# GLU matmuls read their moving operand with a stride of four tokens, and the VectorE pass behind them becomes contiguous

## The diff under test

The eight matmuls of a bank read the 512 tokens of their moving operand in another order: the first 128 columns are tokens 0, 4, 8, ..., the next 128 are tokens 1, 5, 9, ..., so that consecutive columns lie 8 bytes apart in SBUF (bf16) in place of 2. Each PSUM bank, and with it `sg`, then holds the four planes one behind the other. The GLU pass on DVE reads bank and `sg` contiguously in place of with a stride of four float32. What is written to `u_fm`, its layout and all counts of instructions, bytes and semaphores stay as they were. The GLU of the 32 halo tokens (`halo`, `halo_glu`) is untouched.

```diff
@@ def glu(qq, i), on DVE
-            e.scalar_tensor_tensor(out=u_fm[P % 2][:, :, :], in0=g.PS[2 * (P % 2) + 1][:, :].rearrange("p (t f) -> p f t", f=4),
-                                   scalar=bga[:, i:i + 1], in1=sg[:, :].rearrange("p (t f) -> p f t", f=4), op0=ALU.add,
+            e.scalar_tensor_tensor(out=u_fm[P % 2][:, :, :], in0=g.PS[2 * (P % 2) + 1][:, :].rearrange("p (f t) -> p f t", f=4),
+                                   scalar=bga[:, i:i + 1], in1=sg[:, :].rearrange("p (f t) -> p f t", f=4), op0=ALU.add,
                                    op1=ALU.mult).then_inc(u_ok, 1)
@@ def half(qq, i, W, bank, first, ld, sem), on TensorE
             for k in range(8):
-                ins = e.matmul(g.PS[bank][:, :], lhsT=W[:, k, i * 128:(i + 1) * 128], rhs=g.hT[:, qq, k, :], start=(k == 0), stop=(k == 7))
+                ins = e.matmul(g.PS[bank][:, :], lhsT=W[:, k, i * 128:(i + 1) * 128], rhs=g.hT[:, qq, k, :].rearrange("p (t f) -> p f t", f=4), start=(k == 0), stop=(k == 7))
             ins.then_inc(sem, 1)
```

## What the kernel has to compute

```python
proj = jnp.einsum('bld,de->ble', h, w_in[i])          # h: LayerNorm of x, 1024 channels
xs, z, bm, cm, dt_raw, glu, cgate = jnp.split(proj, SPLITS, axis=-1)
...                                                    # Mamba-2 group -> y_ssm
glu = glu + b_glu[i]                                   # 2048 channels: 1024 'a', 1024 'b'
u = glu[..., :D_CONF] * jax.nn.sigmoid(glu[..., D_CONF:])
u = causal_depthwise_conv(u, conf_conv_w[i], conf_conv_b[i])     # width 31
u = jax.nn.silu(layer_norm(u, conf_ln_g[i], conf_ln_b[i]))
y_conf = u * jax.nn.silu(cgate)
mix = jnp.concatenate([y_ssm, y_conf], axis=-1)
...                                                    # output projection, LayerNorms, gate
```

## Baseline

| what | value |
|---|---|
| time, median of 3 runs (lowest to highest) | 1332.52 us (1328.26 to 1370.34) |
| the profiled execution's own time | 1331.85 us |
| its span on the slowest core (all cores) | 1330.2 us (1315.6 to 1330.2) |
| TensorE busy, span | 955.9 us, 72% |
| DVE busy, span | 768.8 us, 58% |
| 655 to 740 us (prologue, then the first half of quarter 0): TensorE, DVE busy of 85 us | 58.69, 54.46 us; granted clock 0.81 |
| 740 to 790 us (second half of a quarter): TensorE, DVE busy of 50 us | 38.24, 29.63 us; granted clock 0.93 |
| 840 to 885 us (first half of a quarter, for the most part): TensorE, DVE busy of 45 us | 41.41, 19.66 us; granted clock 1.00 |
| GLU matmuls (line 1504), 639 to 928 us | 512 matmuls, granted clock 0.76 to 1.00 |

### One profiled run, no edit

How to read it: one execution, slowest core, us unless ns; L and a number is a source line. 1 busy time by engine, 2 the same in 40 slices (tenths; PEclk the granted TensorE clock), 3 DMA queues, 4 the chain that set the end, 5 groups by cost and what they waited for, 6 DMA issues and landing times. The chain is left out here.

```text
span 1330.2 us, 20095 instructions; the slowest of 8 cores (1315.6 to 1330.2 us)
## 1 busy us (share of the span) xinstructions
PE 955.9 (72%) x6152; PEld 487.2 (37%) x6250; DVE 768.8 (58%) x1452; ACT 482.3 (36%) x660; POOL 545.0 (41%) x520
## 2 busy tenths in 40 slices
PE   2686898877887878753476787987655777878853
PEld 1343444323433433332234454463522233333321
DVE  3657865356556576543492545545433477777773
ACT  3455444244444444432110261615153233333231
POOL 5432610013554345476560140405142345666655
PEclk9898999979999998965687898998876899999976
DMA  9673100000000000091713111110904922221001
GB/s 214 153 140 99 45 20 2 2 4 1 20 18 5 17 18 19 3 127 32 148 22 51 30 34 32 30 35 12 136 13 147 207 66 80 80 79 48 33 32 63
DMA packets 102975, 77.07 MB, mean 58 GB/s; under 512 B 60822, under 2 KB 91798, under 8 KB 102872
## 3 DMA queue, kind: packets, MB, share of 16 engines
q1 hardware_dynamic: 76248, 56.30, 15.4%
q0 software_dynamic: 25472, 19.43, 11.0%
q10 hardware_dynamic: 1152, 0.06, 0.1%
HBM read 78.17 MB, written 17.04 MB: 72 GB/s over the span
## 5 line engine op out<-in xcount | busy, mean ns | idle before, releaser
L906 PE MATMUL bank<-hT_s,W_s 128*128 128x512 bf16 x498 | 130.0, 406 | 35.4 <-DVE raw_s L452 24.7
L1314 POOL TENSOR_TENSOR nn_s<-nn_s,CL_s 128x1024 f32<-128x1024 f32 x16 | 41.6, 2599 | 224.2 <-DVE nn_s L1389 224.2
L1504 PE MATMUL bank<-hT_s,W_s 128*128 128x512 bf16 x490 | 121.9, 400 | 7.2 <-PEq L92 5.9
L1549 PE MATMUL bank<-Wcg_s,hT_s 128*128 128x512 bf16 x251 | 70.5, 428 | 56.3 <-DVE gy_s L1395 55.7
L452 DVE CAST raw_s<-bank 128x512 bf16<-128x512 f32 x88 | 61.3, 697 | 82.9 <-PE bank L906 82.9
L919 PE MATMUL bank<-raw_s,diag_s 128*128 128x512 bf16 x333 | 90.7, 391 | 25.3 <-DVE raw_s L452 13.2
L738 ACT ACTIVATE x_c_s<-bank,c4b_s 128x512 bf16<-128x512 f32 x78 | 53.8, 689 | 129.2 <-PE bank L919 129.0
L906 PEld LDWEIGHTS bank<-hT_s,W_s 128*128 128x128 bf16 x512 | 49.3, 102 | 101.3 <-issue 57.5
L1884 PE MATMUL bank<-W_s,hT_s 128*128 128x512 bf16 x244 | 71.9, 437 | 8.9 <-DVE xr_s L1740 3.8
L1535 PE MATMUL bank<-W_s,ut_s 128*128 128x128 bf16 x1024 | 66.8, 225 | 13.8 <-DMA ut_s<-U_dram 13.8
L382 POOL TENSOR_TENSOR xin_s<-xin_s,gz_s 128x1024 f32<-128x1024 f32 x16 | 34.1, 2129 | 103.3 <-DVE xin_s L586 103.3
(11 more groups left out here) (249 smaller groups left out, 2167.0 us busy)
## 6 DMA issues: line engine op xcount, KB each, us to landing
xin_s<-xa SPq DMA_DIRECT2D x32, 512.0 KB, 7.3
xr_s<-xa SPq DMA_DIRECT2D x16, 512.0 KB, 8.7
out<-h_s SPq DMA_DIRECT2D x16, 512.0 KB, 3.9
W_s<-w_in POOLq DMA_DIRECT2D x12, 512.0 KB, 23.2
ut_s<-U_dram SPq DMA_DIRECT2D x32, 136.0 KB, 3.4
YS_dram<-xn_s SPq DMA_DIRECT2D x16, 256.0 KB, 2.8
U_dram<-u_fm_s SPq DMA_DIRECT2D x32, 128.0 KB, 2.9
W_s<-w_out POOLq DMA_DIRECT2D x2, 2048.0 KB, 23.7
```

The source lines that it names most:

```text
L906: ins = e.matmul(g.PS[0][:, :], lhsT=w, rhs=g.hT[:, q % 4, k, :], start=(k == 0), stop=(k == 7))
L1504: ins = e.matmul(g.PS[bank][:, :], lhsT=W[:, k, i * 128:(i + 1) * 128], rhs=g.hT[:, qq, k, :], start=(k == 0), stop=(k == 7))
L1549: ins = e.matmul(g.PS[6][:, :], lhsT=x[:, k, :], rhs=Wcg[:, k, h * 512:(h + 1) * 512], start=(k == 0), stop=(k == 7))
```

## Measured

The kernel now needs 5.3% more time.

| | before | after |
|---|---|---|
| median | 1331.84 us (4 runs, 1328.26 to 1370.34) | 1400.94 us (4 runs, 1399.83 to 1402.26) |
| ratio, 95% interval | | 1.0529 [1.0503, 1.0555] |
| span of the profiled execution, slowest core | 1330.2 us | 1398.2 us |

A forecast was written before the change was run, and what follows sets the result against it. TensorE was taken to bound first halves, a matmul-ScalarE-DVE loop second halves, DVE the prologue: savings of 0, 2 and 2.5 us, about 4.5 off 1332.5, with nothing added by TensorE. Predicted 1329 us, 8 in 10 between 1321 and 1361.

The forecast's parts named there:

- TensorE's price: GLU matmuls in the Conformer phase: the strided moving read keeps 0.216 us a step at full clock, adding nothing.
- Its rival on the slow side: GLU matmuls: 68 ns more each, 35 us over 512, 1358 us net; slower by over 2% had chance 0.23.
- the likelier case: GLU matmuls: the stride is free, extra weight-load time perhaps hidden behind streaming; 1329 us, within 2% had chance 0.75.
- half speed: GLU matmuls: strided read at half speed, over 1420 us; no chance of its own, slower by over 2% 0.23.
- the path's share: Of the slow rival's 35 us on 512 GLU matmuls, some 30 us were put on the path.
- The DVE pass with contiguous operands: GLU pass on DVE: about 690 ns in place of 1130, about 0.44 us less each, 14 us busy time over 32.
- nearly none of it lies on the path: Of DVE's 14 us saving little counts; nothing for 12 first-half passes, where DVE waits for TensorE.
- the 4.5 us that were forecast: Whole kernel: the shorter DVE passes take about 4.5 us off 1332.5.
- 2.5 forecast: Prologue, 8 GLU passes: DVE nearly without idle time, TensorE close behind; 2.5 us saved.
- The 2 us forecast for the second halves of the quarters: Second halves, 12 GLU passes: about 0.15 us saved each beside DVE's waits on ScalarE, 2 us in all.

## Looking back

### Why the prediction was wrong

**The main cause.** The kernel took 1400.94 us in place of 1331.84, because reading 512 moving columns 8 bytes apart made the step of a GLU matmul 0.451 us in place of 0.216. With the strided read alone, without the new DVE pass, the kernel took 1399.98 us, as much as the whole change (1400.94); with the new DVE pass alone, without the strided read, it took 1328.05 us beside 1330.58 for the kernel before.

**The step that failed: TensorE's price.** The prediction held it for likelier that a strided moving read keeps the pace of 0.216 us, and so forecast 1329 us, by way of an argument about something else: that the longer load of strided weights may be hidden behind the streaming of the columns. That says nothing of columns that are themselves strided. Its rival on the slow side added the difference of two weight loads (17 ns for 128 columns) to each 128 moving columns, 68 ns a matmul, for 1358 us. The measured addition is 235 ns a matmul, 3.5 times that. The direction of the rival was right, and the likelier case had no row behind it: no moving operand in the trace of before was strided. Varying the weight load showed why its difference misled. Weight loads of 128 columns took 98, 100, 114, 143 and 144 ns with contiguous, stride-2, stride-4, stride-8 and stride-16 columns. They grow with the number of 16-byte lines too, but by about 0.45 ns a line (143 - 114 over 64 lines); the moving operand pays 1.76. The price of one of TensorE's two reads was not the price of the other.

**What sets that price.** Eight orders of the moving columns in one kernel gave 0.216 us with eight columns in a 16-byte line, 0.226 with four, 0.45 with two and 0.90 to 0.92 with one. Pairs of neighbours 16 bytes apart cost as much as single columns 8 bytes apart (0.450 and 0.451), and contiguous runs of 128 in another order cost nothing. So for the moving operand each 16-byte line takes about 1.76 ns, however many of its columns are taken, and the step is that or the pace of the columns, whichever is longer. At a granted clock of 0.53 the step with columns 8 bytes apart was still 0.45 us, while that of contiguous matmuls rose from 0.216 to 0.427 at half clock: the price is one of time, not of TensorE's cycles. Where in the chip the line is served wasn't tried.

**Why not over 1420 us.** The prediction also named half speed, with over 1420 us. The step did fall to half speed, but the kernel ended at 1401, because the path's share was put too high. At full clock the 512 matmuls would cost 512 x 0.235 = 120 us more; the stretches that grew did so by 73.6 us (6.67 in the prologue, then 22.91, 21.51 and 22.53 in three quarters), and the rest of the span was 5.6 us shorter in these two traces. First halves of a quarter, full of TensorE work, took nearly all of it (27.09 to 41.56 us in quarter 1, 14.5 of 15.0). Second halves took under half (46.90 to 53.94), since TensorE had stood idle there for 11.8 us, nearly all of it in wait for DVE behind the LayerNorm statistics, and now stands idle for 5.2. The prologue, the GLU of the first quarter, took least, 6.7 of 30: the recorded time of its GLU matmuls rose from 36.0 us (with the new DVE pass alone) to only 59.5 (with the whole change), since part of the contiguous ones had run at half clock already, and TensorE's idle time there fell from some 31 to about 17 us.

**What was right.** The DVE pass with contiguous operands was put at 690 ns and took about 750 in place of 1130. That nearly none of it lies on the path was right as well: with the DVE pass alone the period of a GLU block and its two convolutions stayed 7.26 us, and the wait behind the pass took up the gain. Of the 4.5 us that were forecast 2.5 are in the medians, a ratio of 0.9981 [0.9961, 1.0002], so the whole gain is not clear of zero. In the trace the prologue was 1.8 us shorter (2.5 forecast): 63.2 to 64.9 us on the eight cores in place of 65.2 to 66.7. The 2 us forecast for the second halves of the quarters did not show: the one of quarter 1 took 47.18 us, and 46.90 before.

### What to carry to other kernels

Before moving a stride from one engine's operand to another's, ask which engine sets the pace in that stage: here 0.38 us a pass was taken from DVE, which waited for TensorE anyway, and 16 x 0.235 = 3.8 us for each such pass was laid on TensorE. For a bf16 moving operand count the 16-byte lines it touches: four columns in a line were nearly free (0.226 against 0.216 us), two doubled the matmul. A row of a neighbouring operation (here the weight load) tells that a cost exists; its size has to come from the operation itself.

### What the runs showed of the hardware that was not expected

- The step at stride 4 is the same at half and at full granted clock (0.45 us), so a matmul held up by its operand neither lost by the low clock nor gained by the high one.
- Loads of contiguous weights took 115 ns (median) beside matmuls that read with a stride of 4, and 98 beside contiguous ones.
- In the run with eight orders TensorE was recorded as busy without a gap in the stretches of stride 8 and of stride 16 (the latter with eight gate matmuls between), and the mean granted clock there was 0.69 each time; at stride 4 just before it was 1.00. Within the sixteen matmuls of stride 8 it was 1.00 from 752 to 753 us and 0.50 from 758 to 764, and on the seven other cores they also began at 1.00 and ended at 0.50 (TensorE's busy time and instructions first, the granted clock third from the end):

```profile
738.95:746.30 7.35, 7.35 (x23) 1.97 (x21) 0.69 (x1) 0.69 (x1) 0.00 (x0) 1.00 0.00 0
750.00:764.50 14.50, 14.50 (x22) 2.07 (x20) 0.69 (x1) 0.69 (x1) 0.00 (x0) 0.69 0.00 0
768.00:786.00 18.00, 18.00 (x27) 3.18 (x25) 10.19 (x26) 2.93 (x4) 2.35 (x1) 0.69 0.18 31
```

  The contiguous convolution matmuls that followed the stride-8 run still ran at 0.50 and paid for it: eight of them took 1.03 us at 764.37, where they took 0.61 at 735.15.

```profile
735.15 0.61 PE L1551 MATMUL bank<-W_s,ut_s 128*128 128x128 bf16 x8
...
764.37 1.03 PE L1551 MATMUL bank<-W_s,ut_s 128*128 128x128 bf16 x8
```

  Full busy time in a profile is not the same as work at full pace.
